# Output projection as three products of rounded parts, in another order of units, with the residual and expert 0's weights loaded later and elsewhere

## What was changed

The products of the output projection become three products of rounded parts (high by high, high by low, low by high). `w_o` is loaded in two halves of its columns; ScalarE makes their high parts and GpSimd their low parts. `merged` is split by ScalarE and VectorE, a chunk at a time. The units run in the order of `WO_UNITS`. The residual is loaded once the branch projections are done, and experts 0 and 1 are loaded after the last unit; their high parts are made after the last tile is modulated. The weight buffers of the expert ring, `x2` and the `pairs` buffers of the end have new addresses.

```diff
+GU_AT = [27648, 4096, 8192]
+X2_AT = 0
+MERGED_HI = 27648
+H2_BEHIND = [5, 6, 7]
+WO_UNITS = [(0, 0), (1, 0), (0, 1), (1, 1), (2, 0), (2, 1), (3, 0), (3, 1)]
...
-        x2 = at(B_X, 4096).rearrange("p (n d) -> p n d", n=NT)
+        x2 = at(X2_AT, 4096).rearrange("p (n d) -> p n d", n=NT)
...
-        gu_full = [at(C_GU + 4096 * i, 4096) for i in range(RING)]
+        gu_full = [at(GU_AT[i], 4096) for i in range(RING)]
...
-        pairs = [at(8192 * i, 8192).rearrange("p (q d) -> p q d", q=TOPK) for i in range(PBUF)]
+        pairs = [at(4096 + 8192 * i, 8192).rearrange("p (q d) -> p q d", q=TOPK) for i in range(PBUF)]
...
             sp.wait_ge(pe_unit, UNITS + GATE_UNITS)
-            sp.dma_start(wo, w_o[0].rearrange("(k p) f -> p k f", p=P)).then_inc(s_wo, 16)
-            sp.dma_start(x2, xt).then_inc(s_xr, 16)
+            for i in range(2):
+                sp.dma_start(wo[:, :, 512 * i:512 * i + 512],
+                             w_o[0].rearrange("(k p) f -> p k f", p=P)[:, :, 512 * i:512 * i + 512]).then_inc(s_wo[i], 16)
...
             sp.wait_ge(pe_y, KD)
+            sp.dma_start(x2, xt).then_inc(s_xr, 16)
...
-            w_gate_up(0, 0)
-            w_gate_up(1, 1)
             for n in range(NT):
+                if n == NT - 1:
+                    sp.wait_ge(pe_wo, 2 * NT)
+                    w_gate_up(0, 0)
+                    w_gate_up(1, 1)
                 sp.wait_ge(dve_h2r, n + 1)
...
+            for i in range(2):
+                for k in range(KD):
+                    lo_part(wo_lo[:, k, 512 * i:512 * i + 512], wo[:, k, 512 * i:512 * i + 512], wo_hi[i][k],
+                            act_whi, UNITS + GATE_UNITS + KD * i + k + 1, pool_wlo)
...
+            def wo_high(i):
+                act.wait_ge(s_wo[i], 16)
+                for k in range(KD):
+                    act.copy(wo_hi[i][k], wo[:, k, 512 * i:512 * i + 512]).then_inc(act_whi, 1)
+
+            wo_high(0)
+            for m in range(KD):
+                act.wait_ge(dve_m, 3 * m + 3)
+                act.copy(merged_hi[:, m, :], merged[:, m, :]).then_inc(act_mh, 1)
+            act.wait_ge(pe_y, KD)
+            wo_high(1)
...
             for n in range(NT):
-                if n:
-                    h2_out(n - 1)
-                act.wait_ge(dve_u, 4 * n + 4)
+                if n == 2:
+                    h2_out(0)
+                elif n == 3:
+                    h2_out(1)
+                    h2_out(2)
+                act.wait_ge(dve_u, 2 * WO_UNITS.index((n, 1)) + 2)
...
+            act.wait_ge(dve_h2r, NT)
             for n in range(2):
                 for q in range(QUARTERS):
                     high_quarter(n, n, n, q, 1)
...
+            def merged_low(m):
+                dve.wait_ge(act_mh, m + 1)
+                dve.tensor_tensor(merged_lo[:, m, :], merged[:, m, :], merged_hi[:, m, :].bitcast(F32),
+                                  ALU.subtract).then_inc(dve_ml, 1)
...
-            pe.wait_ge(dve_m, 3 * KD)
-            pe.wait_ge(s_wo, 16)
...
-            for u in range(2 * NT):
-                n, i = u // 2, u % 2
+            for u, (n, i) in enumerate(WO_UNITS):
                 if u >= 4:
                     pe.wait_ge(dve_u, 2 * (u - 4) + 1)
                 for k in range(KD):
-                    mm = pe.matmul(bank[4 + u % 4][:, :], merged[:, k, P * n:P * n + P],
-                                   wo[:, k, 512 * i:512 * i + 512], start=(k == 0), stop=(k == KD - 1))
+                    if u == 0:
+                        pe.wait_ge(dve_ml, k + 1)
+                    if n == 0:
+                        pe.wait_ge(pool_wlo, UNITS + GATE_UNITS + KD * i + k + 1)
+                    token, cut = slice(P * n, P * n + P), slice(512 * i, 512 * i + 512)
+                    for part, (a, w) in enumerate(((merged_hi, wo_hi[i][k]), (merged_hi, wo_lo[:, k, cut]),
+                                                   (merged_lo, wo_hi[i][k]))):
+                        mm = pe.matmul(bank[4 + u % 4][:, :], a[:, k, token], w, start=(k == 0 and part == 0),
+                                       stop=(k == KD - 1 and part == 2))
                 mm.then_inc(pe_wo, 1)
-                if n and i == 0:
-                    h2_transposes(n - 1)
-                if n and i == 1:
-                    router(n - 1)
+                if u == 5:
+                    router(0)
+                elif u == 6:
+                    router(1)
+                if u in (4, 5, 6):
+                    h2_transposes(u - 4)
+                if u == 7:
+                    router(2)
```

More of the change, by code:

```diff
@@ L103 @@
 C_OH, C_AT, C_ACT, C_XG, C_HTS = 26624, 27136, 31744, 33344, 37440
+GU_AT = [27648, 4096, 8192]
+X2_AT = 0
+MERGED_HI = 27648
+WO_HI = [[31744, 32256, 32768, 14336, 14848, 42560, 43072, 44640], [4096 + 512 * k for k in range(8)]]
+H2_BEHIND = [5, 6, 7]
+WO_UNITS = [(0, 0), (1, 0), (0, 1), (1, 1), (2, 0), (2, 1), (3, 0), (3, 1)]
 RING = 3
@@ L182, in build @@
         wo = at(B_WO, 8192).rearrange("p (k f) -> p k f", k=KD)
-        x2 = at(B_X, 4096).rearrange("p (n d) -> p n d", n=NT)
+        x2 = at(X2_AT, 4096).rearrange("p (n d) -> p n d", n=NT)
+        merged_hi = rounded("merged_hi", MERGED_HI, 4096).rearrange("p (k t) -> p k t", k=KD)
+        merged_lo = rounded("merged_lo", A_HT, 4096).rearrange("p (k t) -> p k t", k=KD)
+        wo_lo = rounded("wo_lo", B_WO, 8192).rearrange("p (k f) -> p k f", k=KD)
+        wo_hi = [[rounded(f"wo_hi_{i}_{k}", WO_HI[i][k], 512) for k in range(KD)] for i in range(2)]
         xs = at(C_XS, 4096).rearrange("p (n d) -> p n d", n=NT)
@@ L188, in build @@
         ysh = at(C_YSH, 4096).rearrange("p (n d) -> p n d", n=NT)
-        a2row, sh2row = at(C_YSH, D), at(C_YSH + D, D)
+        a2row, sh2row = at(C_YSH, D), at(B_TMP + 1024, D)
         def quarters(v):
@@ L195, in by_row @@
             return v.rearrange("p (a k f) -> p a k f", a=2, k=KD)
-        gu_full = [at(C_GU + 4096 * i, 4096) for i in range(RING)]
-        gu_lo = [rounded(f"gu_lo_{i}", C_GU + 4096 * i, 4096) for i in range(RING)]
+        gu_full = [at(GU_AT[i], 4096) for i in range(RING)]
+        gu_lo = [rounded(f"gu_lo_{i}", GU_AT[i], 4096) for i in range(RING)]
         gu_hi = [rounded(f"gu_hi_{i}", C_HI + 4096 * i, 4096) for i in range(2)]
@@ L308, in build @@
         s_wpb = sem("s_wpb")
-        s_wo = sem("s_wo")
+        s_wo = [sem(f"s_wo_{i}") for i in range(2)]
         s_xr = sem("s_xr")
@@ L370, in build @@
         dve_m = sem("dve_m")
+        act_mh = sem("act_mh")
+        dve_ml = sem("dve_ml")
         pe_wo = sem("pe_wo")
@@ L1315, in _ @@
                 dve.tensor_tensor(merged[:, m, :], t1, t2, ALU.add).then_inc(dve_m, 1)
+                if m:
+                    merged_low(m - 1)
+            merged_low(KD - 1)
             dve.wait_ge(s_xr, 16)
@@ L1323, in h2_out, with modulated @@
                                 bank[1][:, :].rearrange("p (k t) -> p k t", k=4)).then_inc(dve_h2, 1)
[L1325 to L1337, removed]
+            def modulated(n):
                 dve.wait_ge(act_ss, NT + n + 1)
@@ L1346, in _ @@
                 dve.tensor_tensor(xs[:, n, :], xs[:, n, :], sh2row, ALU.add).then_inc(dve_h2r, 1)
+            for u, (n, i) in enumerate(WO_UNITS):
+                if u in H2_BEHIND:
+                    h2_out(H2_BEHIND.index(u))
+                dve.wait_ge(pe_wo, u + 1)
+                cut = slice(512 * i, 512 * i + 512)
+                ut = wo_tmp[:, 512 * (u % 2):512 * (u % 2) + 512]
+                if u >= 2:
+                    dve.wait_ge(dve_u, 2 * u - 2)
+                dve.tensor_tensor(ut, bank[4 + u % 4][:, :], gt1[:, cut], ALU.mult).then_inc(dve_u, 1)
+                dve.wait_ge(dve_u, 2 * u + 1)
+                dve.tensor_tensor(x2[:, n, cut], x2[:, n, cut], ut, ALU.add).then_inc(dve_u, 1)
+                if i:
+                    modulated(n)
             h2_out(NT - 1)
```

## The computation

```python
def token_mixer(...):
    ...
    return (g_a * y_a + g_b * y_b) @ w_o            # merged (512 x 1024) @ w_o (1024 x 1024), fp32

h = rmsnorm(x, g_mix[l]) * (1.0 + sc1) + sh1
x = x + gt1 * token_mixer(h, ...)
h = rmsnorm(x, g_ffn[l]) * (1.0 + sc2) + sh2
y = swiglu(h, ws_gate, ws_up, ws_down) + routed_experts(h, *route(h, w_router, e_bias), ...)   # 64 experts, top 8
x = x + gt2 * y
return rmsnorm(x, g_final)
```

## Where the time went without the edit

| quantity | value |
|---|---|
| median of 3 runs (lowest to highest) | 1344.48 us (1344.03 to 1350.18) |
| the profiled execution: its own time, its span | 1345.57 us, 1343.8 us |
| TensorE busy, mean granted clock | 1247.3 us (93%), 0.976 |
| VectorE, ScalarE, GpSimd busy | 806.0 us, 551.8 us, 485.7 us |
| stretch 462 to 478 us: granted clock, DMA rate | 0.89, 373 GB/s |
| stretch 478 to 527 us: granted clock, TensorE busy | 1.00, 48.0 of 49 us |
| stretch 527 to 545 us: granted clock, TensorE busy | 0.82, 13.2 of 18 us |
| load of w_o, 4096 KB, issue to landing | 16.1 us |

### Its profile

How to read it: one execution, slowest core, us unless ns; L and a number is a source line. 1 busy time by engine, 2 the same in 40 slices (tenths; PEclk the granted TensorE clock), 3 DMA queues, 4 the chain that set the end, 5 groups by cost and what they waited for, 6 DMA issues and landing times.

```text
span 1343.8 us, 16710 instructions
## 1 busy us (share of the span) xinstructions
PE 1247.3 (93%) x5462; PEld 874.3 (65%) x5463; DVE 806.0 (60%) x1503; ACT 551.8 (41%) x856; POOL 485.7 (36%) x326
## 2 busy tenths in 40 slices
PE   1899999999999998988999999999999999999956
PEld 1777787877775444555677767767776776777622
DVE  8536501433453244759877777677777767777427
ACT  3332223433331013124565555565555655555311
POOL 1334444224551002204445444444544454444200
PEclk9799999999999999899999999999999999999978
DMA  9766533014117240337899999999999999999478
GB/s 359 234 219 233 185 95 94 17 50 125 48 32 289 81 170 16 133 140 299 303 376 351 349 352 338 342 348 328 367 352 355 379 374 376 353 382 356 167 262 304
DMA packets 118096, 333.72 MB, mean 248 GB/s; under 512 B 18691, under 2 KB 67362, under 8 KB 89250
## 3 DMA queue, kind: packets, MB, share of 16 engines
q1 hardware_dynamic: 97936, 299.48, 60.9%
q0 software_dynamic: 19008, 33.60, 6.7%
q10 hardware_dynamic: 1106, 0.05, 0.0%
HBM read 328.82 MB, written 39.90 MB: 274 GB/s over the span
## 4 chain that ended last, share of the span: by engine, by line
PE 63%; DVE 6%; DMA 2%; POOL 1%; ACT 1%; issue 1%; SPq 0%; DVEq 0%; POOLq 0%; ACTq 0%
PE bank L2007 26%; PE bank L2027 17%; PE bank L1993 4%; PE bank L1905 4%; PE bank L1710 2%; PE bank L1868 2%; DMA arena<-pair_dram 2%; PE bank L1916 1%; PE bank L1932 1%; PE bank L2015 1%; PE bank L1822 1%; PE bank L1871 1%; DVE arena L1553 1%; POOL w_lo L675 1%; DVE gu_lo L1498 1%
## 5 line engine op out<-in xcount | busy, mean ns | idle before, releaser
L930 ACT CAST gu_hi<-arena 128x1024 fp32r<-128x1024 f32 x264 | 263.1, 1051 | 0.6 <-DMA arena<-in_we_up 0.6
L2027 PE MATMUL bank<-arena 128*128 128x512 f32 x528 | 240.5, 598 | 9.6 <-DVE arena L1510 9.6
L1498 DVE TENSOR_TENSOR gu_lo<-arena,gu_hi 128x1024 fp32r<-128x1024 f32 x195 | 232.9, 1223 | 1.0 <-ACT gu_hi L930 0.6
L738 POOL DMA_INDIRECT arena<-xn_dram,idx_t x66 | 82.5, 1250 | 387.8 <-DVE idx_t L1485 351.1
L675 POOL TENSOR_TENSOR gu_lo<-arena,gu_hi 128x1024 fp32r<-128x1024 f32 x69 | 171.9, 2494 | 134.5 <-ACT gu_hi L930 133.0
L2007 PE MATMUL bank<-gu_hi,rows_h 128*128 128x512 f32 x528 | 212.4, 402 | 1.4 <-DVE arena L1453 1.4
L2007 PE MATMUL bank<-gu_hi,rows_l 128*128 128x512 f32 x528 | 206.6, 391 | 0.0
L2007 PE MATMUL bank<-gu_lo,rows_h 128*128 128x512 f32 x528 | 205.8, 390 | 0.0
L675 POOL TENSOR_TENSOR w_lo<-arena,w_hi 128x1024 fp32r<-128x1024 f32 x46 | 118.9, 2587 | 223.3 <-ACT w_hi L821 223.3
L2027 PEld LDWEIGHTS bank<-arena 128*128 128x128 f32 x528 | 95.9, 192 | 107.3 <-issue 95.7
L1710 PE MATMUL bank<-h_hi,w_hi 128*128 128x512 f32 x368 | 148.8, 404 | 3.1 <-POOL w_lo L675 2.9
(11 more groups left out here) (278 smaller groups left out, 1676.8 us busy)
## 6 DMA issues: line engine op xcount, KB each, us to landing
arena<-in_we_gate SPq DMA_DIRECT2D x66, 1024.0 KB, 7.1
arena<-in_we_up SPq DMA_DIRECT2D x66, 1024.0 KB, 10.1
arena<-in_we_down SPq DMA_DIRECT2D x66, 1024.0 KB, 9.2
arena<-in_w_ada SPq DMA_DIRECT2D x24, 1024.0 KB, 7.1
arena<-in_w_in SPq DMA_DIRECT2D x46, 512.0 KB, 4.2
arena<-pair_dram SPq DMA_DIRECT2D x4, 2048.0 KB, 17.2
arena<-pair_dram SPq DMA_DIRECT2D x8, 1024.0 KB, 15.3
arena<-in_w_o SPq DMA_DIRECT2D x1, 4096.0 KB, 16.1
```

Source lines behind the costliest of these rows:

```text
L738: pool.indirect_dma_start(xg[k], None, xn_dram, bass.IndirectOffsetOnAxis(ap=idx_t[:, k, :], axis=0), bounds_check=last_token, oob_is_err= ...
L930: act.copy(quarters(gu_hi[b])[:, :, q], quarters(gu_full[s])[:, :, q]).then_inc(act_ehi, 1)
L1498: return dve.tensor_tensor(quarters(gu_lo[s])[:, :, q], quarters(gu_full[s])[:, :, q], quarters(gu_hi[b])[:, :, q].bitcast(F32), ALU.subtract)
L2027: mm = pe.matmul(bank[4 + i][:, :], aT[b][:, j, :], wd[s][:, j, 512 * i:512 * i + 512], start=(j == 0), stop=(j == 1))
```

## On the chip

The kernel now needs 0.92% less time.

| quantity | before | after |
|---|---|---|
| median (lowest to highest, runs) | 1345.66 us (1344.03 to 1350.18, 4) | 1334.06 us (1332.64 to 1335.00, 4) |
| profiled execution, its span | 1345.57 us, 1343.8 us | 1334.74 us, 1333.0 us |
| TensorE busy | 1247.3 us | 1234.5 us |

The ratio of the times is 0.9908, with a 95% interval of 0.988 to 0.9935: the kernel is 0.9% faster, 11.6 us between the medians and 10.8 us between the two profiled spans.

The account below looks back on a forecast made before the run. The start of the last router product, at 539.36 us, was taken as the bound: 10.5 us earlier, perhaps 0.7 us from top-k and 0 from the expert loop, so 1344.5 - 11 = 1333.5 us, range 1326 to 1341.

Parts of the forecast that it names:

- eight units: Output projection on TensorE: with three rounded products for each full-fp32 one, from about 57.0 to 44.6 us.
- TensorE is busy without a gap through the projection: Kernel before, output projection from 462.1 to 526.5 us: TensorE was said to have no idle time there.
- The end near 511 us: Output projection: its last unit was to end near 511 us, 15.5 us earlier.
- Overlapped start and clock: First projection unit: may start on early merged chunks at 460.0 us, saving 2.1 us of waiting; first two units had clock 0.89.
- The last tile: Last token tile's modulation on VectorE: steps of 3.4 and 3.27 us were to run alone, ending near 518 us.
- the landing near 524 us: Weights of experts 0 and 1, 4 MB issued near 511 us, were to arrive near 524 us at 373 GB/s.
- Top-k without GpSimd beside it: Top-k chain behind the router: perhaps 0.7 us gained with GpSimd no longer working beside it.
- The expert loop only changes addresses: 0: Expert loop: only buffer addresses change, so no time gained or lost.
- The summed forecast: Whole kernel: 1344.5 us less 11 us gives 1333.5 us.
- The rival: Projection: clock stays at half, units take 89 us, kernel about 1384 us; any slower result had chance 0.04.

## Looking back

### Why the prediction was right, and where it missed

**The main cause is the form of the products.** The kernel is 11.6 us faster, and three rounded products in the place of one full-fp32 product shorten the projection by 11.2 us. The prediction took a projection unit from 6.88 us (8 full-fp32 products) to 5.57 us (24 rounded ones), and eight units from 57.0 to 44.6 us. They took 43.75 us, with 5.47 us for a unit; the 5.57 us came from the expert loop and was 0.1 us too long for each unit. With the products alone put back to full fp32, and all of the reordering kept, the kernel took 1346.4 us, 1.0006 of the kernel before (0.9989 to 1.0023), against 1334.06 us for the change: between the two, the stretch from the branch products to the last unit is 11.2 us longer, and that is the gain. (The medians are 12.3 us apart; in the profiled executions, whose spans are 8.1 us apart, the rest is 2.0 us ahead of the projection and 1.0 us behind the start of the expert loop.) A full-fp32 product takes 859 ns (6.87 us over eight), three rounded ones 684 ns (5.47 us over eight). The Trainium skill, page "FP8 and Floating Point Precision", section "TensorE Precision Notes", says that true fp32 takes four passes through the array; the trace fits that, as 859 ns is 3.8 times the 228 ns of one rounded product. Three in the place of nearly four is what the change buys: a unit takes 0.80 of its time before.

**The rest of the change cancels out.** Seen from the end of the branch products, the kernel with full fp32 products reaches the last unit's end in 61.2 us against 66.5 before, 5.3 us sooner, and then needs 17.6 us to the last router product against 12.9, 4.7 us more. The 5.3 us are the start on early chunks (2.1 us of waiting), the clock that fell behind this wait in the profiled execution before (1.95 us), and the first transposes, which no longer wait for the first tile's norm (1.0 us) and take 0.3 us less. The 4.7 us are the difference of two larger terms: the modulation of the last tile takes 4.2 us less, and the casts that stand behind the late load of the expert weights hold the router product back by 8.9 us. (With the copy put ahead of these casts, the router product starts 8.8 us behind the last unit instead of 17.7.) The prediction had both sides but summed them only with the products, and so didn't say that the reordering brings nothing by itself. It also said that TensorE is busy without a gap through the projection; before the first transposes it stood idle for 0.96 us:

```profile
485.61 1.16 PE L1886 MATMUL bank<-ident,arena 128*128 128x128 f32 x8 [0.96 <-DVE arena L1346]
```

This line is from the timeline of the kernel before, 476 to 487 us (the idle time stands in brackets). The end near 511 us was right all the same, as it was added up from the terms and not from the stretch.

**Overlapped start and clock.** The prediction counted the 2.1 us of waiting, and took the units at full clock. That held: the clock over 460 to 478 us is 1.00, and was 0.89 over 462 to 478 us before. With the chunk-by-chunk start taken away the kernel took 1338.69 us, 4.6 us more; in the profiled execution the wait is 3.5 us and the next five units take 1.9 us more, at a granted clock of 0.91, and the branch products happened to end 3.4 us earlier. Whether the clock falls behind such a wait varied between executions: with only a later copy moved in the kernel before, the same 2.1 us wait was followed by units at full clock (14.02 us for two instead of 15.71). So of what the overlapped start gives, the wait is certain and the 1.95 us are not.

**The last tile.** Its modulation was to run undisturbed and end near 518 us; it took 2.51 us instead of 6.68 and ended at 518.1 us. That GpSimd's splitting beside it had been the cause was tested in the kernel before: with the copy and the exponential put ahead of the casts, so that the splitting came later, the modulation took 2.51 us there too. In the changed kernel it ended well before it was needed: the copy on ScalarE stood behind the eight casts, and the last four of these waited for expert 1's weights. The prediction put the landing near 524 us, the copy near 529, and the last router product near 529; measured were 524.7, 528.5 to 529.1, and 529.1 us. This order on ScalarE holds back the shift, which is 10.2 us at the router product where the last unit ends 15.0 us earlier.

**The steps that missed.** Top-k without GpSimd beside it was to bring 0.7 us. Top-k had little of that contention before: one VectorE step of 0.81 us became 0.29, 0.5 us less. The other 0.7 us of the 1.2 gained between the router and the loop came from the shared expert's products behind the selection, which ran at a granted clock of 1.00 instead of 0.81 (16 matmuls in 7.1 us instead of 8.8); 0.8 us of that was lost again, as TensorE then waited for VectorE. "The expert loop only changes addresses: 0" held in the loop, within 0.2 us; another 0.6 us came back at the very end, where the last load of the pairs was issued in 2.50 us instead of 1.86. In four other traces this step took 1.2 to 3.0 us, so no cause is shown for it. The branch products also ended 1.5 us later in the profiled execution; among the profiled executions of four kernels that are the same up to that point it came at 458.1 to 463.3 us, so a shift of 1.5 us can't be put down to the change. The summed forecast, 1333.5 us, is 0.6 us from the median partly by luck, because these small errors cancel: the units 0.9 us shorter and the router-to-loop stretch 0.5 us shorter than summed, the start 1.5 us and the end 0.6 us longer.

**The rival** with the clock at half through the projection (about 1384 us) didn't come about: all stretches from 460 to 512 us have a granted clock of 1.00. Its price is not the units alone: 1333.5 us and another 44.4 for units of 89 us make 1378 us, and only with the transposes and router products between them doubled too, another 6.1 us, is it 1384.

**What moving the held-back copy showed.** With the copy and the exponential ahead of the casts, the router product starts 9.3 us earlier, but the kernel takes 1332.04 us, only 2.0 us less than with the change as it is. GpSimd's subtractions then run beside top-k, and four VectorE steps take 8.7 us instead of 1.5. With GpSimd's work moved behind top-k these steps are back at 0.43, 0.23, 0.43 and 0.43 us, so GpSimd is their cause; the contention came back in a small cast behind them (3.87 us), TensorE's matmuls behind that ran at a lower clock (eight in 6.18 us instead of 3.65), and the time was 1331.31 us. In the kernel before, the same move of the copy shortened the path to the router product by 4.1 us and lengthened the path behind it by 6.3 us; that kernel took 1346.85 us against 1345.5. The late casts of the change thus cost less than their 9.8 us of waiting suggest: in that wait GpSimd does 11.6 us of work that VectorE would otherwise meet.

### What to carry to other kernels

Price a split of fp32 products from measured rows: here three rounded products took 684 ns where one full-fp32 product took 859. The making of the parts ran in idle time of other engines, and TensorE never waited for it; where it would have to wait, count that against the gain. When a stage gets shorter, look at what sits in program order ahead of the next stage's first input: a copy queued behind casts that wait for a load can decide the gain. And before engines are freed to start earlier, ask which work of GpSimd will then fall beside VectorE's serial chain.

### What the runs showed of the hardware

- A VectorE step on two operands in SBUF can wait for a whole GpSimd step: a 128x32 addition took 2.28 us beside GpSimd's subtractions of 2.37 us each (median), and 0.23 us without them; 128x256 comparisons took 2.47 instead of 0.43. GpSimd loses too: two of its subtractions beside the 128x1024 modulation steps took 3.33 us. Of the steps with one operand beside them, the reciprocal (1.75 us) and the 32 max steps (2.28 us) didn't change, but a 128x256 addition of a constant took 0.81 instead of 0.29 and a cast of 64x3 elements 3.87 instead of 0.16; the cast lasted through the end of one GpSimd step and the whole of the next. The Trainium skill, page "SBUF — State Buffer", section "Who interferes with whom", says that a VectorE instruction with two SBUF inputs contends with a GpSimd one that reads SBUF, and that `cast` and `tensor_scalar` can enter modes that contend with it, in which the one that issues second blocks fully; these rows agree.
- A wait of TensorE of 3.5 us inside steady work cost another 1.9 us in the matmuls behind it, with a granted clock of 0.91 over 18 us; a start without a wait kept 1.00. A wait of 2.1 us was followed by a granted clock of 0.89 over 16 us in one execution and of 1.00 in another of the same code up to there.
